# GpSimd makes the low parts of two of eight weight blocks for the last seven chunks of a streamed projection

## The edit

From chunk 12 on, GpSimd makes the rest of blocks 6 and 7 of a chunk, as soon as ScalarE has rounded the second half. VectorE's second pass of the chunk is then of blocks 4 and 5 alone. TensorE waits for a new semaphore ahead of block 6.

```diff
@@ -948,6 +948,7 @@
 
 HIGH_PLACE = {2: "y", 3: "score", 5: "score", 6: "y"} | {c: c % 2 for c in range(CHUNKS.index("os"), len(CHUNKS))}
 SPLITS = list(HIGH_PLACE)
+SHARED, SHARED_FROM = range(12, len(CHUNKS)), KD - 2
 
 QUERY_CHUNK = len(CHUNKS)
 PEER_HEADS = 8
...
@@ -1110,6 +1111,14 @@
 
                     sp.wait_ge(scaled, KV_HEADS)
                     stream.load(sp, a["w_stream"], GATE_CHUNK)
+
+        @block.gpsimd
+        def _(pool):
+            for c in SHARED:
+                blocks = slice(SHARED_FROM, KD)
+                pool.wait_ge(high_made, 2 * SPLITS.index(c) + 2)
+                pool.tensor_tensor(stream.rest(c)[:, blocks, :], stream.place(c)[:, blocks, :],
+                                   high_part(c, 1)[:, SHARED_FROM - KD // 2:, :].bitcast(F32), ALU.subtract).then_inc(pool_rest_made, 1)
 
         @block.tensor
         def _(pe):
@@ -1144,6 +1153,8 @@
                         if k in (0, KD // 2):
 
                             pe.wait_ge(rest_made, 2 * SPLITS.index(c) + k // (KD // 2) + 1)
+                        if k == SHARED_FROM and c in SHARED:
+                            pe.wait_ge(pool_rest_made, SHARED.index(c) + 1)
                         first, last = i == 0 and k == 0, i == len(chunks) - 1 and k == KD - 1
                         at, w_high = i * KD + k, high_part(c, k // (KD // 2))[:, k % (KD // 2), :]
                         pe.matmul(banks[:, o % 2, :], hi[:, at, :], w_high, start=first, stop=False)
@@ -1509,10 +1520,11 @@
             def split(c, halves=(0, 1)):
 
                 for i in halves:
-                    half = HALVES[i]
+                    end = SHARED_FROM if c in SHARED and i == 1 else HALVES[i].stop
+                    blocks = slice(HALVES[i].start, end)
                     dve.wait_ge(high_made, 2 * SPLITS.index(c) + i + 1)
-                    dve.tensor_tensor(stream.rest(c)[:, half, :], stream.place(c)[:, half, :],
-                                      high_part(c, i).bitcast(F32), ALU.subtract).then_inc(rest_made, 1)
+                    dve.tensor_tensor(stream.rest(c)[:, blocks, :], stream.place(c)[:, blocks, :],
+                                      high_part(c, i)[:, 0:end - HALVES[i].start, :].bitcast(F32), ALU.subtract).then_inc(rest_made, 1)
 
             def split_own():
                 dve.wait_ge(own_high, 1)
```

More of the change, by code:

```diff
@@ L1047, in mix_phase @@
          probs_kept, summed_up, drained, zeroed, gated, y_squared, y_inverted, y_rooted, y_normed, mixed_ready, x1_made,
-         chain, z_opened, gates_opened, qk_logged, y_logged) = (
+         chain, z_opened, gates_opened, qk_logged, y_logged, pool_rest_made) = (
             sem(s) for s in (
@@ L1053, in mix_phase @@
                 "gated", "y_squared", "y_inverted", "y_rooted", "y_normed", "mixed_ready", "x1_made", "chain",
-                "z_opened", "gates_opened", "qk_logged", "y_logged"))
+                "z_opened", "gates_opened", "qk_logged", "y_logged", "pool_rest_made"))
         SMALL = 3
```

## The program it belongs to

```python
def reference(x, p, norm_mix_g, w_in, ...):
    h = rms_norm(x, norm_mix_g[i])
    proj = h @ w_in[i]
    q, k, v, z, xbc, dt_raw, g_att, g_ssm = jnp.split(proj, offsets, axis=-1)
    o_att = window_attention(q, k, v, ...) @ w_o_attn[i]
    o_ssm = ssd_mixer(z, xbc, dt_raw, ...) @ w_o_ssm[i]
    mixed = jax.nn.sigmoid(g_att) * o_att + jax.nn.sigmoid(g_ssm) * o_ssm
    x = x + (mixed @ w_out[i]).astype(x.dtype)
    x = x + peer(rms_norm(x, norm_ffn_g[i]), ...)
    ...
```

## The kernel as it stood

| | |
|---|---|
| median of 3 runs | 922.28 us (919.21 to 924.43) |
| the profiled execution | 925.23 us |
| its span, slowest core (4) | 923.7 us (cores 913.7 to 923.7) |
| granted TensorE clock, cores | 0.923 to 0.936 |
| TensorE busy | 775.7 us (84%) |
| VectorE busy | 565.5 us (61%) |
| ScalarE busy | 282.4 us (31%) |
| GpSimd busy | 211.3 us (23%) |
| read from HBM | 211.69 MB, 230 GB/s over the span |

### Profiler output for the unedited kernel

How to read it: one execution, slowest core, us unless ns; L and a number is a source line. 1 busy time by engine, 2 the same in 40 slices (tenths; PEclk the granted TensorE clock), 3 DMA queues, 4 the chain that set the end, 5 groups by cost and what they waited for, 6 DMA issues and landing times. The chain is left out here.

```text
span 923.7 us, 10199 instructions; the slowest of 8 cores (913.7 to 923.7 us)
## 1 busy us (share of the span) xinstructions
PE 775.7 (84%) x3098; PEld 508.6 (55%) x3098; DVE 565.5 (61%) x1006; ACT 282.4 (31%) x495; POOL 211.3 (23%) x190
## 2 busy tenths in 40 slices
PE   7999999999999989999883748776778767777687
PEld 6677888888888746657662314242333324223235
DVE  5578586675666636667747456465556565575564
ACT  6252331312212135757521212131211222222423
POOL 0315320200200000000003224334333333334460
PEclk8999999999999999999997779899988888877899
DMA  7740242201200747969999899999999999999992
GB/s 213 185 138 24 76 154 98 69 29 41 69 23 1 221 144 265 293 227 322 322 352 298 287 320 348 325 342 324 336 331 333 332 326 325 334 318 317 336 326 97
DMA packets 32054, 212.93 MB, mean 231 GB/s; under 512 B 4624, under 2 KB 6256, under 8 KB 13184
## 3 DMA queue, kind: packets, MB, share of 16 engines
q0 software_dynamic: 20448, 138.04, 45.1%
q1 hardware_dynamic: 11408, 74.23, 24.4%
q10 hardware_dynamic: 144, 0.00, 0.0%
HBM read 211.69 MB, written 0.57 MB: 230 GB/s over the span
## 5 line engine op out<-in xcount | busy, mean ns | idle before, releaser
L1811 PE MATMUL peer_expert_acc<-peer_rows,peer_diagonal 128*128 128x512 f32 x480 | 254.0, 690 | 117.8 <-ACT peer_diagonal L1890 117.8
L1714 POOL DMA_INDIRECT peer_rows<-in_peer_uv,peer_expert x120 | 142.3, 1186 | 487.3 <-DVE peer_expert L1962 246.5
L1811 PEld LDWEIGHTS peer_expert_acc<-peer_rows,peer_diagonal 128*128 128x128 f32 x480 | 104.0, 222 | 260.5 <-issue 260.5
L2014 DVE SCALAR_TENSOR_TENSOR peer_rows<-peer_rows,peer_h 128x1024 f32<-128x1024 f32 x128 | 154.6, 1225 | 113.4 <-DMA peer_rows<-in_peer_uv,peer_expert 105.9
L389 PE MATMUL banks<-split_input,prefix_w_hi 128*128 128x512 f32 x320 | 90.1, 402 | 3.3 <-ACT split_input L631 1.5
L389 PE MATMUL prefix_odd_banks<-split_input,prefix_w_hi 128*128 128x512 f32 x320 | 90.2, 404 | 0.0
L782 DVE SCALAR_TENSOR_TENSOR prefix_conv<-prefix_padded,prefix_taps,prefix_conv 128x1024 f32<-128x1024 f32 x60 | 80.3, 1338 | 6.3
L1883 ACT ACTIVATE peer_hidden<-peer_hidden 128x4 f32<-128x4 f32 (+1 forms) x44 | 9.0, 204 | 230.2 <-DVE peer_rows L2014 230.1
L389 PEld LDWEIGHTS banks<-split_input,prefix_w_hi 128*128 128x128 f32 x320 | 59.5, 190 | 18.9 <-issue 5.6
L389 PEld LDWEIGHTS prefix_odd_banks<-split_input,prefix_w_hi 128*128 128x128 f32 x320 | 60.2, 190 | 15.8 <-issue 2.0
L389 PE MATMUL banks<-split_input,prefix_w_lo 128*128 128x512 f32 x160 | 50.8, 399 | 0.1
(11 more groups left out here) (362 smaller groups left out, 1077.8 us busy)
## 6 DMA issues: line engine op xcount, KB each, us to landing
stream<-in_w_stream SPq DMA_DIRECT2D x23, 2048.0 KB, 11.5
prefix_w_raw<-in_w_xbc SPq DMA_DIRECT2D x20, 512.0 KB, 3.5
prefix_staging<-in_x_t SPq DMA_DIRECT2D x8, 512.0 KB, 6.3
prefix_staging<-in_w_xbc SPq DMA_DIRECT2D x4, 512.0 KB
prefix_staging<-scratch_own_sum POOLq DMA_DIRECT2D x4, 512.0 KB, 4.1
early_chunk<-in_w_stream SPq DMA_DIRECT2D x1, 2048.0 KB, 10.4
apart<-in_w_stream SPq DMA_DIRECT2D x1, 2048.0 KB, 16.4
peer_rows<-in_peer_uv,peer_expert POOLq DMA_INDIRECT x120, 10.6
```

What stands on the lines that cost most here:

```text
L1714: pool.indirect_dma_start(rows[:, r, :], None, a["peer_uv"], bass.IndirectOffsetOnAxis(ap=expert[:, slot:slot + 1], axis=0)).then_inc(gath ...
L1811: mm = pe.matmul(expert_acc[:, half, :], diagonal[:, slot % DIAGONALS, :], rows[:, slot % RING, D + half * HALF:D + (half + 1) * HALF], st ...
L2014: dve.scalar_tensor_tensor(out=u, in0=u, scalar=1.0, in1=h[:], op0=ALU.mult, op1=ALU.mult, accum_out=hidden[:, slot:slot + 1]).then_inc(do ...
```

## Timing with the edit

The edit hardly moved the run time (+0.35%).

With the change the kernel took 925.35 us (median of 22 runs) against 923.31 us before (22 runs); the ratio is 1.0035, 95% interval 1.002 to 1.005, so it is slower by about 3.2 us (1.8 to 4.6). The ratio leaves out executions in which one die ran longer at a lower clock, which the medians contain (their own ratio is 1.0022). The time lies within the predicted range, but the small gain that was forecast is a small loss.

The account below looks back on a forecast made before the run. The prediction took the full DMA engines' weight transfers to bound the stretch; of 8.0 us saved on VectorE only 0.2 us counted, 922.3 - 0.2, about 922.1 us. It forecast 922.0 us, range 917.5 to 927.

Parts of the forecast that it names:

- The change's size on VectorE: Chunks 12 to 18: half of one 2,286 ns VectorE pass saved per chunk, 1.14 us each, 8.0 us in all.
- its way to slower: GpSimd and VectorE hinder each other in memory; two doubled passes lengthen the tail by 4.6 us, to 927; slower 0.12.
- Until chunk 17 it lands in front of the wait for the next transfer: Before chunk 17, VectorE's saving only precedes a wait for weights; a 2 MB chunk lands about every 6 us regardless.
- the sum's -0.2 us: Chunk 18's first VectorE pass, needing ScalarE's half done at about 462.0, moves from 462.27 by only 0.2 us.
- GpSimd's part in time: GpSimd's 2,086 ns operation should be ready before TensorE reaches block six, some 4 us after it began a chunk.

## Review

### Why the prediction was wrong

**The main cause of the measured outcome.** In the stretch of the seven shared chunks (from ScalarE's last gate copy, ahead of them, to GpSimd's first gather, behind the stage) a float32 subtraction of two SBUF operands on VectorE and a subtraction on GpSimd run one after another, never side by side. A chunk's low parts need 2.28 + 1.22 us on VectorE and about 2.1 us on GpSimd, and take the sum: 5.62 us for chunk 16 in the trace, where VectorE alone took 4.49 us before. In the last two chunks VectorE has another operation between its passes that GpSimd doesn't hinder, and the loss is 0.5 us a chunk. Over seven chunks VectorE's passes went from 31.6 to 38.2 us, and the stretch became 0.9 us longer on cores of equal clock. With GpSimd's work taken out (the low parts of those two blocks left out) the same short pass took 1,217 ns instead of 3,251; with GpSimd only filling memory, 1,218 ns; with GpSimd subtracting on data of its own that nobody waits for, beside VectorE's full work, cores at the full clock (a mean granted clock of 0.92 or more) took 920.1 us instead of 914.6. This agrees with the Trainium skill, "SBUF — State Buffer", section "SBUF: two separate sides": VectorE and GpSimd share a port pair that is locked for a whole instruction, by a VectorE operation with two SBUF inputs against a GpSimd operation that reads SBUF. The runs here show the exclusion and where it ends: the operation with a PSUM input kept its 0.69 us in the midst of GpSimd's, and the fill excluded nobody. That a port is what they share, no run here shows.

**The change's size on VectorE: the step that failed.** The prediction took 1.14 us off each of seven chunks, 8.0 us in all, and put GpSimd's 2,086 ns beside it. The short pass by itself was near that (1.22 us, a cut of 1.07 us a chunk), and GpSimd's own part was right (2.24 us once it could run). But they don't overlap: VectorE's passes grew by 6.6 us. The prediction had the mechanism, as its way to slower, but as a chance and not as the case: it gave faster (0.1) and slower (0.12) nearly the same weight, so that the time fell within its range is no merit of its sum. Its price for that way, two passes of 2.3 us in the tail, 4.6 us, was too high as well: the tail grew by 0.9 us at equal clock. The Trainium skill, "Perfetto Trace Analysis", section "Optimizing Scalar/DVE Operations", warns that moving work between these two engines "might not help"; here VectorE's passes got 21% longer (38.2 against 31.6 us).

**"Until chunk 17 it lands in front of the wait for the next transfer": half right.** The prediction said that what VectorE saves there only lengthens a wait for the weight transfer. The DMA engines are full, and even 7.4 us less on VectorE gave nothing measurable at the whole kernel (ratio 0.9996, interval 0.9982 to 1.0009, with six blocks and no GpSimd work). On cores at a clock of 0.81 the stretch is 68.50 us with either 24.2 or 31.6 us of VectorE passes: there VectorE has slack, but it is TensorE that ScalarE waits for and not the transfer. On cores at the full clock the stretch went from 65.6 to 63.7 us (the span from 914.6 to 913.4 us, each with a standard error of 0.7), so the 0.2 us of the prediction was probably too little there. And the slack works in one direction. The prediction asked only what a shorter VectorE brings and not how much a longer one may take: with 38.2 us ScalarE waits for TensorE and no longer for the transfer ahead of chunk 18 (all eight cores of the profiled execution), and VectorE's idle time ahead of its passes is down from 6.3 to 0.3 us on the slowest core.

**The tail: the sum's -0.2 us came out as +0.9 us.** The prediction let the first pass of the last chunk, 18, begin 0.2 us sooner, because it needs ScalarE's half. On a core at a steady clock of 0.81, counted from the start of the stretch, it began 0.9 us later (43.16 against 42.25 us), and TensorE's first matmul of that chunk (45.59 against 44.69 us) and the end of the stretch (69.39 against 68.49 us) moved with it. The pass no longer waits for ScalarE but for VectorE's own order: the gating of the last attention output stands in front of it, and behind chunk 17's second pass, which ended 1.1 us later (41.76 against 40.67 us). On cores at the full clock the stretch became 2.0 us longer in the mean (67.6 against 65.6).

**GpSimd's part in time: right.** The prediction had GpSimd's blocks ready before TensorE reaches them. No wait of TensorE in the stretch was ended by GpSimd on any core of the changed kernel; 4.5 to 7.4 us a core were ended by VectorE in the profiled execution. Keeping the wait with a GpSimd that only fills memory cost nothing measurable (913.9 against 913.4 us without it).

**A term that was missing.** TensorE stops for VectorE in the last chunks, most often before chunk 18, and after some such stops the granted clock falls to 0.50 for some 3 us: eight 128x512 matmuls at 0.63 us instead of 0.39, 1.6 us later. Three of eight cores before and eight of ten with the change show it. At 1.6 us each that is an estimate of 0.6 us a core before and 1.3 us after, 0.7 of the 2.0 us; three of the eleven cores had it earlier in the stretch, where it may cost less. The count is small, and why it falls on one core and not on another wasn't tried.

**What stays open.** In the result's runs the loss was 3.2 us (1.8 to 4.6), beside the experiments 1.3 us (ratio 1.0014, 1.0000 to 1.0029). The stretch explains 0.9 us at the low clock and 2.0 us at the full one. Whether the rest in the result's runs is chance or a lower clock elsewhere isn't settled. Of the 18 runs with the change that its ratio counts, the slowest core had a mean clock of 0.904 to 0.915 in 11 (median 925.8 us) and of 0.927 to 0.940 in 7 (median 923.7 us); the kernel before took 922.9 us in the median of its 17 runs under 925 us, but only one execution of it has clocks there (0.923 to 0.936). In the profiled execution with the change cores 0 and 1 had a granted clock of 0.77 between 550 and 650 us, where all cores before had 0.86 to 0.93. So for the size of the loss in those runs a lower clock remains a rival, which the experiments could not test: there three quarters or more of the cores of either kernel had such clocks.

### What to carry to other kernels

Before work is moved from VectorE to GpSimd, look at the operands: where VectorE's operations have both inputs in SBUF and GpSimd's reads SBUF, add the two durations instead of taking the larger. A quick test is a GpSimd operation on a spare tile beside the old kernel: if VectorE's records grow, the two exclude one another there, and the move has to be priced as a sum. And where an engine has slack behind a transfer, ask in both directions: a cut may bring nothing while an addition of the same size costs.

### What the runs showed of the hardware

- A record can hold a wait that no view calls one: the short pass was shown as 3,251 ns of busy VectorE, of which 1,217 are work, and "idle before" said 0.0. A half-size operation that takes longer than its full-size neighbour is the sign to look for.
- On GpSimd a fill of 128x1024 float32 took 0.95 us and a subtraction of that size 1.9 to 2.2 us when it could run; its record was up to 4.5 us long when it had to wait.
- Cores at a steady granted clock of 0.81 went through the stretch in 68.50 us to within 0.03 us, sixteen cores of three kernels alike (the kernel before, six blocks on VectorE alone, the same with GpSimd filling) and on two chips; the changed kernel took 69.40 us on its six such cores. Such cores measure a change of some tenths of a microsecond that the whole kernel's time doesn't resolve.
- Two stops of 0.8 and 1.5 us, both ended by VectorE, came ahead of the fall of TensorE's clock from 1.00 to 0.50, that is from 2.4 to 1.2 GHz, on core 0 with the change. Two stops of 0.6 and 1.5 us came ahead of one on core 3 of the kernel before, and of none on its core 6.
